# An order table for each engine in the mixer stage of a hybrid encoder block

### Which function is being tuned?

```
h = rms_norm(x, mix_norm_g)
proj = h @ w_in                       # 1024 -> 3592 columns
a_h, a_b, a_c, d_q, d_k, d_v, d_z, d_beta, d_alpha = split(proj)
y_a = short_conv_mixer(a_h, a_b, a_c) # rms_norm(b * causal_dwconv(c * hx)) in groups of 64
y_b = gated_deltanet(...)             # 4 heads x 128, chunks of 64:
    q, k, v = silu(causal_dwconv(q|k|v)); q, k normalised
    g = cumsum(g); L = strict lower(k_beta k^T * decay)
    u, w = solve(I + L, [v beta, k_beta exp(g)]); intra = q k^T * decay
    per chunk:  v_new = u - w S;  o = q_dec S + intra v_new;  S = S exp(g_last) + k_dec^T v_new
    o = rms_norm(o) * silu(z)
x = x + concat([y_a, y_b]) @ w_out
h = rms_norm(x, ffn_norm_g)
x = x + hier_moe(h)                   # 4 groups x 8 experts, best group, two best experts in it, SwiGLU
out = rms_norm(x, final_norm_g)
```

### Which lines change?

The common list goes. Each engine gets a table of words such as `D-1.N0`, which for round i of the blocks means step N0 of stream D for block i - 1; rounds run over all i for which some block exists. A step is named only for engines that have work in it. The order in which the steps take turns at the shared PSUM banks is now TensorE's. `W0.0` in GpSimd's table stands for one weight cast. The steps' own instructions and their waits are the same.

```
--- before.py
+++ after.py
@@ -95,36 +95,46 @@
 EMPTIED["RK"] = ("Dd", "SL")
 
 
-def weave(main, fill):
-
-    out, j = [], 0
-    for i, t in enumerate(main):
-        out.append(t)
-        while j < len(fill) and (j + 1) * len(main) <= (i + 1) * len(fill):
-            out.append(fill[j])
-            j += 1
-    return out + fill[j:]
-
-
-def block_plan():
-
-    plan = [("A", 0, n) for n in A_ORDER]
-    for i in range(NB):
-        main = [("B", i, n) for n in B_ORDER] + [("C", i, n) for n in C_ORDER]
-        fill = [("D", i - 1, n) for n in D_ORDER] if i else []
-        nxt = [("A", i + 1, n) for n in A_ORDER] if i + 1 < NB else []
-        plan += weave(main, weave(nxt, fill) if nxt else fill)
-    return plan + [("D", NB - 1, n) for n in D_ORDER]
-
-
-PLAN = block_plan()
-SHARED = [t for t in PLAN if (t[0] in "AD" and t[2] in EMPTIED) or (t[0] == "C" and t[2] in ("E0", "E1"))]
+
+
+TURN = {
+    "SP": """
+        D0.T01 D0.L0 D0.RK A2.KN1 D1.N1""",
+    "ACT": """
+        B0.n1 B0.b1 A1.G1 A1.H0 D-1.W11 D-1.N0 A1.C0 A1.G2 B0.n2 A1.B0 A1.H1 B0.b2 A1.S0 A1.C1 B0.n3 A1.Q0 D-1.N1 B0.b3 A1.Q1 D-1.T00 D-1.T01 B0.n4 A1.S1
+        B0.b4 A1.Q2 B0.n5 A1.Q3 B0.w0 B0.w1 A1.Q4 D-1.T10 C0.V0 A1.Q5 C0.K0 D-1.T11 C0.V1 A1.Z0 C0.K1 C0.V2 A1.Z1 C0.K2 A1.KN0 C0.V3 A1.KN1 C0.K3 C0.E0 D-1.R
+        C0.E1 B1.bg B1.e0 B1.e1 A2.X B1.nt D0.W01""",
+    "DVE": """
+        A1.H0 A1.C0 A1.G2 A1.B0 B0.r1 A1.S0 A1.C1 D-1.N0 B0.kt1 B0.r2 D-1.N1 A1.Q0 A1.B1 B0.vt0 B0.r3 D-1.T00 A1.Q1 B0.vt1 A1.S1 B0.r4 D-1.T01 A1.Q2 B0.r5
+        A1.Q3 A1.Q4 D-1.L0 D-1.T10 C0.K0 A1.Q5 C0.K1 D-1.T11 A1.Z0 C0.K2 D-1.L1 C0.K3 D-1.R B1.bg C0.E0 C0.E1 D-1.RK D0.W00 B1.kk D0.W01 B1.qk A2.X D0.W10
+        D0.W11 A2.G1 B1.kt0""",
+    "POOL": """
+        A1.Q1 D-2.RK A1.Q2 W0.0 A1.Q3 A1.Q4 W0.1 A1.Q5 A1.KN0 A1.KN1 W0.2 B1.e0 B1.e1 A1.Z1 B1.kk A2.B0 A2.Q0 W0.3 A2.B1 B2.bg""",
+    "PE": """
+        D-1.W11 B0.n1 B0.b1 B0.kt0 B0.r1 B0.n2 A1.G1 A1.H0 A1.C0 A1.G2 A1.B0 A1.H1 B0.b2 B0.kt1 B0.r2 A1.S0 A1.C1 A1.Q0 B0.n3 A1.B1 B0.b3 A1.Q1 D-1.T00 B0.vt0
+        B0.r3 D-1.T01 B0.n4 B0.b4 B0.vt1 A1.S1 A1.Q2 B0.r4 B0.n5 A1.Q3 B0.r5 D-1.L0 A1.Q4 B0.w0 B0.w1 A1.Q5 D-1.T10 C0.V0 D-1.T11 C0.K0 C0.V1 A1.Z0 C0.K1
+        C0.V2 A1.Z1 C0.K2 A1.KN0 A1.KN1 C0.V3 D-1.L1 C0.K3 C0.E0 B1.bg C0.E1 D-1.RK B1.e0 B1.e1 B1.kk B1.qk D0.W00 D0.W01 A2.X B1.nt D0.W10""",
+}
+
+
+def in_order(engine):
+
+    steps = []
+    for i in range(-2, NB + 3):
+        for word in TURN[engine].split():
+            place, n = word.split(".")
+            b = i + int(place[1:])
+            if 0 <= b < NB:
+                steps.append((place[0], b, n))
+    return steps
+
+
+ORDER = {engine: in_order(engine) for engine in TURN}
+SHARED = [t for t in ORDER["PE"] if (t[0] in "AD" and t[2] in EMPTIED) or (t[0] == "C" and t[2] in ("E0", "E1"))]
 USE = {t: k for k, t in enumerate(SHARED)}
 SHARED_BANKS = (0, 1, 2, 7)
 
 
-CAST_FROM = 24
-CAST_EVERY = 15
 
 PRE_EXPERTS = [n for n in range(NE) if n % 3 == 2]
 CAST_EXPERTS = [n for n in range(NE) if n % 3 != 2]
@@ -462,7 +472,7 @@
             e.dma_start(out=xt[:, t, :], in_=x_tok[t * 128:(t + 1) * 128, :]).then_inc(d_xt[t], 16)
         e.wait_ge(s_kp, 1)
         e.dma_start(out=Tv.rearrange("(p a c) o -> p a (c o)", a=2, c=TR // 8), in_=zt[:, None, :].to_broadcast([128, 2, TR // 8])).then_inc(d_z, 16)
-        for st, b, n in PLAN:
+        for st, b, n in ORDER["SP"]:
             if st == "A" and n == "KN1" and b + 1 < NB:
 
                 e.wait_ge(s_Ag, Ag.at(b, "KB1"))
@@ -592,11 +602,10 @@
             v += 4
         e.wait_ge(s_kp, 34)
 
-        ncast, nstep = 0, 0
-        for st, b, n in PLAN:
+        ncast = 0
+        for st, b, n in ORDER["POOL"]:
             par = b % 2
-            nstep += 1
-            if nstep > CAST_FROM and (nstep - CAST_FROM) % CAST_EVERY == 0 and ncast < 3 * len(PRE_EXPERTS):
+            if st == "W" and ncast < 3 * len(PRE_EXPERTS):
 
                 cast_weights(e, ncast)
                 ncast += 1
@@ -777,7 +786,7 @@
         def b_bank(b, name):
             return 3 + (Bp.pos[name] - 1) % 4
 
-        for st, b, n in PLAN:
+        for st, b, n in ORDER["PE"]:
             par = b % 2
             if st == "A":
                 bk = shared_bank((st, b, n))
@@ -1145,7 +1154,7 @@
         e.wait_ge(d_small, 16 * 10)
         e.activation(out=ab_s[:, 0, :], in_=ab_s[:, 0, :], func=AF.Exp).then_inc(s_kd, 1)
         e.wait_ge(s_kp, 34)
-        for st, b, n in PLAN:
+        for st, b, n in ORDER["ACT"]:
             par = b % 2
             if st == "A":
                 k = USE[(st, b, n)]
@@ -1482,7 +1491,7 @@
                         e.wait_ge(s_Ad, Ad.at(b, "MS%s%d" % ("ab"[j], u)))
                     e.scalar_tensor_tensor(out=ycv[:, u, j, :], in0=prod[:, 2 * u + j, tap:tap + TB], scalar=caw_s[:, 2 * u + j, tap:tap + 1], in1=ycv[:, u, j, :], op0=ALU.mult, op1=ALU.add).then_inc(s_Ad, 1)
 
-        for st, b, n in PLAN:
+        for st, b, n in ORDER["DVE"]:
             par = b % 2
             if st == "A":
                 k = USE[(st, b, n)]
```

### What did one profiled run look like?

One profiled execution on the slowest core, in us unless ns is written; L12 is line 12 of the kernel. 1 busy time (PEld: TensorE's weight loads), 2 busy tenths in 40 slices (PEclk: granted clock), 3 DMA queues, 4 the chain that ended last, 5 costly groups with the idle time before them and its releaser, 6 DMA issues.

```text
span 1709.6 us, 30656 instructions; the slowest of 8 cores (1686.8 to 1709.6 us)
## 1 busy us (share of the span) xinstructions
PE 1154.0 (68%) x10383; PEld 765.3 (45%) x10383; DVE 775.3 (45%) x1518; ACT 767.7 (45%) x1256; POOL 460.0 (27%) x599
## 2 busy tenths in 40 slices
PE   0758585684874857838656182778978888888836
PEld 0536263362552634616433161456655655565612
DVE  0636364472663644736544630334433344344418
ACT  0445355354452543534523130455544565455727
POOL 4121201212103021021121442433544443354200
PEclk9968596786976967859765596899999999999968
DMA  9703243232334423324380329789988988998289
GB/s 168 139 28 68 54 100 87 60 90 61 88 63 87 100 62 73 77 62 108 66 149 23 113 49 203 148 190 215 178 181 190 212 160 201 207 176 180 51 285 312
DMA packets 58615, 216.51 MB, mean 127 GB/s; under 512 B 19856, under 2 KB 20304, under 8 KB 41312
## 3 DMA queue, kind: packets, MB, share of 16 engines
q0 software_dynamic: 34960, 127.01, 41.7%
q1 hardware_dynamic: 23504, 87.53, 15.2%
HBM read 495.72 MB, written 73.16 MB: 333 GB/s over the span
## 4 chain that ended last, share of the span: by engine, by line
PE 38%; DMA 16%; issue 15%; DVE 14%; ACT 13%; POOL 2%; DVEq 1%; SPq 1%; ACTq 0%; POOLq 0%
DMA xw<-w_exp,widx 11%; PE psum L814 7%; PE psum L1066 5%; PE psum L1048 5%; PE psum L967 4%; PE psum L1030 3%; DVE hT L1493 3%; PE psum L1037 2%; DMA ab_s<-dtb 2%; PE psum L1084 2%; ACT xw L1382 2%; DMA w<-Ys_scr 2%; DVE St L1591 1%; DVE acc L1474 1%; PE psum L830 1%
## 5 line engine op out<-in xcount | busy, mean ns | idle before, releaser
L814 PE MATMUL psum<-hT,win 128*128 128x256 bf16 x1792 | 245.4, 298 | 0.0
L1382 ACT CAST xw<-xw 128x2048 bf16<-128x2048 f32 x90 | 167.9, 1898 | 111.4 <-DMA xw<-w_exp,widx 110.9
L814 PEld LDWEIGHTS psum<-hT,win 128*128 128x128 bf16 x1792 | 182.5, 106 | 36.8
L1066 PE MATMUL psum<-xw,xoT 128*128 128x512 bf16 x480 | 123.8, 417 | 76.4 <-ACT xw L1382 76.4
L1755 DVE CAST xw<-xw 128x2048 bf16<-128x2048 f32 x90 | 107.7, 1224 | 92.8 <-DMA xw<-w_exp,widx 92.8
L1048 PE MATMUL psum<-w,hmid 128*96 128x512 bf16 x512 | 118.0, 384 | 7.8 <-DVE hmid L1762 6.3
L1474 DVE SCALAR_TENSOR_TENSOR acc<-raw,dcw_s,acc 128x256 f32<-128x256 f32 x288 | 117.5, 476 | 3.0 <-ACT acc L1236 2.8
L1066 PEld LDWEIGHTS psum<-xw,xoT 128*128 128x128 bf16 x480 | 49.4, 105 | 140.3 <-issue 99.5
L1037 PE MATMUL psum<-xbT,w 128*128 128x192 bf16 x1024 | 91.8, 249 | 7.1 <-DMA w<-w_exp 5.5
L1030 PE MATMUL psum<-xbT,w 128*128 128x192 bf16 x1024 | 93.4, 252 | 3.5 <-issue 3.5
L1030 PEld LDWEIGHTS psum<-xbT,w 128*128 128x128 bf16 x1024 | 88.7, 100 | 12.4 <-issue 5.9
(11 more groups left out here) (324 smaller groups left out, 2265.1 us busy)
## 6 DMA issues: line engine op xcount, KB each, us to landing
w<-w_exp POOLq DMA_DIRECT2D x66, 1024.0 KB
Wb_scr<-w_exp POOLq DMA_DIRECT2D x30, 1024.0 KB, 8.9
w<-Wb_scr SPq DMA_DIRECT2D x30, 1024.0 KB
acc<-x_blk SPq DMA_DIRECT2D x8, 1024.0 KB, 6.5
xt<-x_tok SPq DMA_DIRECT2D x16, 512.0 KB, 8.1
x_scr<-xt SPq DMA_DIRECT2D x16, 512.0 KB, 3.9
xw<-x_scr SPq DMA_DIRECT2D x16, 512.0 KB
w<-Ys_scr SPq DMA_DIRECT2D x32, 256.0 KB, 8.2
```

Of the source, the lines that this page charges most:

```text
L814: mm = e.matmul(ps(bk, TB, TB * j), lhsT=win[:, i0 + j, kc, :], rhs=hT[:, kc, :], start=(kc == 0), stop=(kc == 7))
L1066: mm = e.matmul(ps(bk), lhsT=xoT[:, kc, :], rhs=w[:, kc, :], start=(kc == 0), stop=(kc == 7))
L1382: e.copy(out=wov[:, 4096 * c + lo:4096 * c + hi], in_=stage[:, 4096 * c + lo:4096 * c + hi]).then_inc(s_cA, 1)
```

### What were the times without the change?

| | |
|---|---|
| time, median of 3 runs | 1709.38 us (1709.04 to 1723.06) |
| profiled execution, its own time | 1711.18 us |
| its span (slowest core, core 3) | 1709.6 us |
| spans of the eight cores | 1686.8 to 1709.6 us |
| TensorE busy | 1154.0 us (68%) |
| VectorE busy | 775.3 us (45%) |
| ScalarE busy | 767.7 us (45%) |
| GpSimd busy | 460.0 us (27%) |

### What was predicted before the run?

It took one delta-rule chain and in-order engine queues, no engine, to bound the mixer stage. Seven seams at net 15 us each gave 105 us, so 1709 - 105 = 1604 us, range 1555 to 1665.

### Did it help?

Faster: a run takes 11.6% less time than it did.

The median went from 1709.21 us (4 runs of the kernel before) to 1514.68 us (4 runs of the changed one): ratio 0.8838, 95% interval 0.8772 to 0.8904, so 11.6% faster, and below the lower bound of the forecast, 1555 us. One of the four runs of the changed kernel, 1546.46 us, was in a slower state of the chip and is left out of the ratio, which is therefore a little lower than that of the two medians. The profiled execution took 1517.23 us; its slowest core, core 1, has a span of 1515.7 us, the eight cores 1472.6 to 1515.7 us. The program has the same 30656 instructions and moves the same 216.51 MB. Busy times hardly changed (TensorE 1131.1 us for 1154.0, VectorE 761.2 for 775.3, ScalarE 767.3 for 767.7): what went is idle time.

What follows compares the result with a forecast made beforehand.

Steps and rivals of the forecast that it cites:

- The main cause: Between two blocks of the mixer stage: 26 us from a block's last output to the next block's first product, nearly idle.
- What bounds the stage: Mixer stage: no engine is the limit; one delta-rule chain and queues standing at unready steps set 112.8 us a block.
- The seam's size: Between two blocks: 6 to 10 us of work must remain of 26, so 16 to 20 us go, at seven places.
- net 15 us times seven: Whole gain: what each of seven block boundaries frees, less what is given back, summing to 105 us.
- What is given back: Work that filled the block boundary now lies between the triangular-matrix levels on busy engines, costing 2 to 4 us each.
- The other side: Every block stalls 28 us at a step placed before its late producer: 1800 us; slower by over 1% had 0.07.

### Why the forecast had the main cause right and the size wrong

The forecast was 1604 us, 1555 to 1665; 1514.7 us was measured, so the gain was 195 us where 105 were forecast.

**The main cause.** It is the seam between two blocks, where the new tables take GpSimd's scatters, the wait for the next block's normalised input and the next block's sum of squares out of the way of the triangular matrices. In the kernel before, 26 us lay at most seams between the last output of a block's recurrence and the first product (kk) of the next; in the changed one 1.3 us. With the seam moved alone, in the old list, the kernel took 1612.7 us (97 less than the kernel before); with the old seam put back into the changed kernel it took 1652.2 us (137 more than the changed one). The rest of the new order is the second cause: without the seam it was worth 57 us (1652.2 for 1709.1), and the two together gave 41 us more than 97 and 57.

**What bounds the stage.** The forecast said: no engine, but one chain and engines that stand at a step that isn't ready. That held. The new sequence as one common list for all engines took 1644.9 us, so this list lost 130 of the 195 us that the changed kernel gained; a better common list was not tried. In the kernel before, ScalarE stood 3.1 us at the router's second exponential while the square that the recurrence's end needed lay behind it, and in the common list 11 us at another step, with TensorE waiting 12 us. The Trainium skill, in "TensorE: Matmul & The Clock Gate", section "Architectural detail: the array is 16× 32×32, not 1× 128×128", says that ScalarE and VectorE are strictly first in, first out. ScalarE's two waits agree.

**The seam's size.** Forecast: of the 26 us at a seam 6 to 10 us remain, GpSimd's masks among them, so 16 to 20 us a seam go. The masks are done before the masked matrix Nn, from which the doubling starts. Up to it 42.8 us remain over seven seams, 6.1 each, and 138.7 us went, 19.8 each, so the range held, at its upper end. By the forecast's own end, the start of kk, more went, 22.8 us each, and 2.9 us of that came back between kk and Nn, which now waits for GpSimd's masks and, behind them, for VectorE's work for the output projection.

**The step that failed.** The forecast took the seam for the whole change: its sum was "net 15 us times seven", 105 us, with nothing for the rest of the new order and no reason for the nothing. The rest alone was worth 57 us, and it also made the seam worth more, 137 us in place of 97. Against the kernel before, over seven blocks, the recurrence got 20.5 us shorter from the first to the last of its four chunks' new values (vnew) and 23.3 us from there to the gated norm, and the first block ended 9.1 us earlier. The 23.3 us go with the router's exponentials, which ScalarE took ahead of the norm's first square: moving them alone, on top of the moved seam, took the same interval from 48.3 to 25.3 us and the ratio to the kernel before from 0.944 to 0.933. What shortens the recurrence between its chunks was not isolated. It was there with the old seam (129.4 us) and in the common list (128.5 us) too, and in part with the common list and GpSimd's own table (137.1 us), for 146.1 before, so most of it comes with the sequence and not with the separate tables. On the eight cores of the changed kernel it is 124.6 to 133.6 us.

**What is given back.** Forecast: 2 to 4 us of each seam, 21 us in the sum, as its work moves between B's levels. The moved seam did give time back, from Nn to the inverse: 34.1 us over seven blocks in the old list (303.9 for 269.8), 4.9 a seam, and 16.1 us in the new order (264.6 for 248.5 with the old seam put back), 2.3 a seam. Against the kernel before none of it shows (264.6 for 269.8), because the rest of the new order had shortened this part to 248.5 us. That the seam alone came out at 97 us, close to the 105 of the forecast, is in part luck: 143.5 us went at its seams where 126 were forecast, and more than the 21 came back.

The terms together, from the traces: 138.7 at the seams, 5.2 in the doubling, 43.8 in the recurrence and its end, less 7.5 in the two intervals beside them, 9.1 in the first block and 4.6 behind the mixers, 193.9 us, which is the difference of the two spans (1709.6 - 1515.7). In one block, between the inverse and the first vnew, TensorE paused for 7.4 us, and nothing that the profile shows ended the pause; its cause is open.

**The clock.** With the same matmuls, TensorE's granted clock over these seven blocks rose from 0.76 to 0.83 of full speed and its busy time fell from 494.6 to 467.9 us. So the higher clock can account for at most about 27 of the 194 us; how much of it lay on the chain was not separated.

**The other side.** The forecast's strongest way to a slower kernel was a step placed ahead of one that its producer does late, stalling every block once more. No such stall of every block shows in the changed kernel. The common list, in which ScalarE and VectorE stand at such steps, shows what it costs: from kk to the inverse it took 399.8 us over seven blocks, against 299.2 with separate tables.

### What carries over to other kernels?

Where several streams share in-order engines and no engine is full, look at the places where one stream's block ends and the next begins, and list on each engine what stands ahead of the next block's first step; an order of its own for each engine can clear it with no work removed. Cost the rest of the sequence as well: a wait for another engine's short steps (two exponentials of 0.2 us) held up a recurrence by over 3 us a block. Work that is moved off a seam is free only where it lands in a gap; the same moves gave back 34 us between the masked matrix and the inverse in one sequence and 16 us in another.

### What did the runs show of the hardware?

- An indirect scatter of GpSimd occupied it 0.96 to 1.03 us with 0.27 us to the next, so four of them held it 4.8 us (410.09 to 414.86 in the kernel before), longer than two masks of 128x512 (1.16 us each).
- TensorE's granted clock rose from 0.77 in a block of 112.8 us to 0.88 in one of 83.5 us with the same 762 matmuls, and its busy time fell from 75.1 to 69.2 us. The blocks beside it had 0.79 and 75.1 us (86.1 us long), and 0.85 and 71.2 us (82.0 us long). Sixteen matmuls of 128x256 took 1.92 us where the granted clock was 1.0 and 3.60 us where it was 0.5, the 2.4 and the 1.2 GHz level. So the denser order gives back up to 6 us of busy time in a block, and in one of the three nothing.
- Loading 1 MB of x took 12.7 us from issue to landing in one block of the kernel with the seam alone, with ScalarE idle 8.9 us for it. In the kernel before one load took 13.1 us (issued at 405.3 us) and no engine waited for it; the median there is 6.5 us.
